# A gated DeltaNet layer: the first chunk of every head without the work on its zero state

## What was changed

In the first chunk of an even unit the state is zero. There, the two products with it are left out, and so are the memset of the state, the residual and the scaling of the product with q; semaphores are raised in their place. The triangular product reads the scaled v itself, and the new state and the chunk's output are plain copies out of their banks. The state is now counted four times for each unit instead of five. All other chunks keep their instructions, apart from a semaphore raised by VectorE in the odd units, which is gone.

```diff
 TensorE
                 for c in range(NCH):
-                    passed(pe, "state_done", u, c + 1)
+                    fresh = par == 0 and c == 0
                     if c == 0:
                         passed(pe, "v_scaled", u, 4)
-                    nc.tensor.matmul(bank[2][:, 0:DV], cvk[:, par, c * P:(c + 1) * P], state[:, :],
-                                     start=True, stop=True).then_inc(S["ks_done"], 1)
-                    passed(pe, "og_done", u, max(c - 1, 0))
-                    passed(pe, "qs_scaled", u, c)
-                    nc.tensor.matmul(bank[3][:, 0:DV], cvq[:, par, c * P:(c + 1) * P], state[:, :],
-                                     start=True, stop=True).then_inc(S["qs_done"], 1)
+                    if fresh:
+                        pe.sem_inc(S["ks_done"], 1)
+                        pe.sem_inc(S["qs_done"], 1)
+                    else:
+                        passed(pe, "state_done", u, c)
+                        ...
                     fill(in_chunk[c][0])
                     if c == 0:
                         passed(pe, "merge_d_out", u, 3)
-                    passed(pe, "r_done", u, c + 1)
-                    nc.tensor.matmul(bank[4][:, 0:DV], u_fin[:, c, :], r_rhs, start=True, stop=True
-                                     ).then_inc(S["x_done"], 1)
+                    if not fresh:
+                        passed(pe, "r_done", u, c + 1)
+                    nc.tensor.matmul(bank[4][:, 0:DV], u_fin[:, c, :], vt[:, 0, :] if fresh else r_rhs,
+                                     start=True, stop=True).then_inc(S["x_done"], 1)
 ScalarE
-                    scale_q(u, c)
+                    if par == 0 and c == 0:
+                        act.sem_inc(S["qs_scaled"], 1)
+                    else:
+                        scale_q(u, c)
 VectorE
-                if par == 0:
-                    passed(dve, "qs_done", u, 0)
-                    nc.vector.memset(state[:, :], 0.0).then_inc(S["state_done"], 1)
-                else:
-                    dve.sem_inc(S["state_done"], 1)
                 for c in range(NCH):
-                    ...
-                    stt(out=r_rhs, in0=bank[2][:, 0:DV], scalar=neg_egc[:, u, c:c + 1], in1=vt[:, c, :],
-                        op0=ALU.mult, op1=ALU.add).then_inc(S["r_done"], 1)
+                    fresh = par == 0 and c == 0
+                    if fresh:
+                        dve.sem_inc(S["r_done"], 1)
+                    else:
+                        ...
                     passed(dve, "kv_done", u, c + 1)
+                    if fresh:
+                        passed(dve, "qs_done", u, 0)
+                        nc.vector.tensor_copy(state[:, :], bank[4][:, DV:2 * DV]).then_inc(S["state_done"], 1)
+                    else:
+                        ...
+                    if fresh:
+                        nc.vector.tensor_copy(o_raw[:, 0, :], bank[5][:, 0:DV]).then_inc(S["o_done"], 1)
+                    else:
+                        ...
```

More of the change, by code:

```diff
@@ L161, in build @@
             ks_done=4, qs_done=4, r_done=4, qs_scaled=4, x_done=4, x_out=4,
-            kv_done=4, av_done=4, state_done=5, o_done=4, o_squared=4, o_step=4, o_pow=4,
+            kv_done=4, av_done=4, state_done=4, o_done=4, o_squared=4, o_step=4, o_pow=4,
             o_turned=4, og_done=4, og_hi_done=4, og_lo_done=4, out_done=4, y_added=4,
@@ L531, in body @@
                 for c in range(NCH):
-                    passed(pe, "state_done", u, c + 1)
+                    fresh = par == 0 and c == 0
                     if c == 0:
                         passed(pe, "v_scaled", u, 4)
-                    nc.tensor.matmul(bank[2][:, 0:DV], cvk[:, par, c * P:(c + 1) * P], state[:, :],
-                                     start=True, stop=True).then_inc(S["ks_done"], 1)
-                    passed(pe, "og_done", u, max(c - 1, 0))
-                    passed(pe, "qs_scaled", u, c)
-                    nc.tensor.matmul(bank[3][:, 0:DV], cvq[:, par, c * P:(c + 1) * P], state[:, :],
-                                     start=True, stop=True).then_inc(S["qs_done"], 1)
+                    if fresh:
[3 more added lines that the diff above has]
+                        passed(pe, "state_done", u, c)
+                        nc.tensor.matmul(bank[2][:, 0:DV], cvk[:, par, c * P:(c + 1) * P], state[:, :],
+                                         start=True, stop=True).then_inc(S["ks_done"], 1)
+                        passed(pe, "og_done", u, max(c - 1, 0))
+                        passed(pe, "qs_scaled", u, c)
+                        nc.tensor.matmul(bank[3][:, 0:DV], cvq[:, par, c * P:(c + 1) * P], state[:, :],
+                                         start=True, stop=True).then_inc(S["qs_done"], 1)
                     if c >= 2:
@@ L1093, in body @@
                     make_n(u + 1, other)
-                if par == 0:
-                    passed(dve, "qs_done", u, 0)
-                    nc.vector.memset(state[:, :], 0.0).then_inc(S["state_done"], 1)
-                else:
-                    dve.sem_inc(S["state_done"], 1)
-                for c in range(NCH):
-                    passed(dve, "ks_done", u, c + 1)
-                    passed(dve, "v_scaled", u, c + 1)
-                    passed(dve, "x_done", u, c)
-                    stt(out=r_rhs, in0=bank[2][:, 0:DV], scalar=neg_egc[:, u, c:c + 1], in1=vt[:, c, :],
-                        op0=ALU.mult, op1=ALU.add).then_inc(S["r_done"], 1)
+                for c in range(NCH):
+                    fresh = par == 0 and c == 0
+                    if fresh:
+                        dve.sem_inc(S["r_done"], 1)
+                    else:
+                        passed(dve, "ks_done", u, c + 1)
+                        passed(dve, "v_scaled", u, c + 1)
+                        passed(dve, "x_done", u, c)
+                        stt(out=r_rhs, in0=bank[2][:, 0:DV], scalar=neg_egc[:, u, c:c + 1], in1=vt[:, c, :],
+                            op0=ALU.mult, op1=ALU.add).then_inc(S["r_done"], 1)
                     if c == 0:
@@ L1119, in body @@
                     passed(dve, "kv_done", u, c + 1)
-                    passed(dve, "qs_done", u, c + 1)
-                    stt(out=state[:, :], in0=state[:, :], scalar=e_gl[:, u, c:c + 1], in1=bank[4][:, DV:2 * DV],
-                        op0=ALU.mult, op1=ALU.add).then_inc(S["state_done"], 1)
+                    if fresh:
+                        passed(dve, "qs_done", u, 0)
+                        nc.vector.tensor_copy(state[:, :], bank[4][:, DV:2 * DV]).then_inc(S["state_done"], 1)
+                    else:
+                        passed(dve, "qs_done", u, c + 1)
+                        stt(out=state[:, :], in0=state[:, :], scalar=e_gl[:, u, c:c + 1], in1=bank[4][:, DV:2 * DV],
+                            op0=ALU.mult, op1=ALU.add).then_inc(S["state_done"], 1)
                     passed(dve, "av_done", u, c + 1)
-                    passed(dve, "qs_scaled", u, c + 1)
                     passed(dve, "o_turned", u, c - 1)
                     passed(dve, "o_squared", u, c - 1)
-                    nc.vector.tensor_tensor(o_raw[:, c % 2, :], bank[5][:, 0:DV], qss, ALU.add
-                                            ).then_inc(S["o_done"], 1)
+                    if fresh:
+                        nc.vector.tensor_copy(o_raw[:, 0, :], bank[5][:, 0:DV]).then_inc(S["o_done"], 1)
+                    else:
+                        passed(dve, "qs_scaled", u, c + 1)
+                        nc.vector.tensor_tensor(o_raw[:, c % 2, :], bank[5][:, 0:DV], qss, ALU.add
+                                                ).then_inc(S["o_done"], 1)
                     if c >= 2:
```

## What the kernel has to compute

```python
def step(S, inp):
    q_c, a_c, u_c, w_c, k_c, gl_c = inp
    v_new = u_c - jnp.einsum('bhck,bhkv->bhcv', w_c, S)
    o_c = jnp.einsum('bhck,bhkv->bhcv', q_c, S) + jnp.einsum('bhij,bhjv->bhiv', a_c, v_new)
    S = S * gl_c[..., None, None] + jnp.einsum('bhck,bhcv->bhkv', k_c, v_new)
    return S, o_c
...
S0 = jnp.zeros((bsz, H, dk, dv), jnp.float32)
_, o = lax.scan(step, S0, xs)
```

## Where the time went without the edit

| | |
|---|---|
| median of 3 runs | 1222.18 us (1219.55 to 1223.29) |
| the profiled execution | 1221.72 us, its span 1219.9 us |
| busy: TensorE, VectorE, GpSimd, ScalarE | 1110.8, 846.3, 588.8, 451.5 us |
| chain that ended last: TensorE, GpSimd, VectorE, issue | 63%, 11%, 11%, 10% of the span |
| TensorE idle ahead of projection matmuls (L403) until w_lo (L1340) | 10.2 us in 10 waits |
| TensorE idle ahead of the product with the state (L535), until the state (L1121) | 15.9 us in 17 waits |
| mean granted TensorE clock | 0.983 of full |

### One profiled run, no edit

One profiled execution on the slowest core, in us unless ns is written; L12 is line 12 of the kernel. 1 busy time (PEld: TensorE's weight loads), 2 busy tenths in 40 slices (PEclk: granted clock), 3 DMA queues, 4 the chain that ended last, 5 costly groups with the idle time before them and its releaser, 6 DMA issues.

```text
span 1219.9 us, 19507 instructions
## 1 busy us (share of the span) xinstructions
PE 1110.8 (91%) x5628; PEld 908.8 (75%) x5628; DVE 846.3 (69%) x1888; ACT 451.5 (37%) x1038; POOL 588.8 (48%) x819
## 2 busy tenths in 40 slices
PE   3887899999999999999999999999999999999984
PEld 3775678777887778777787778787787777887763
DVE  4776685876758585776758586685858777585835
ACT  4641433343242433334343433324243333334333
POOL 2354544475344734465344744456343843456413
PEclk9898999999999999999999999999999999999988
DMA  9921312213122321123121321213212222213002
GB/s 311 317 61 55 79 40 62 57 52 80 40 61 56 80 55 48 51 69 81 39 62 39 82 69 35 62 46 89 56 49 52 63 69 54 62 39 96 21 35 121
DMA packets 150753, 88.30 MB, mean 72 GB/s; under 512 B 29446, under 2 KB 145320, under 8 KB 150696
## 3 DMA queue, kind: packets, MB, share of 16 engines
q1 hardware_dynamic: 150696, 87.73, 26.2%
HBM read 78.28 MB, written 9.44 MB: 72 GB/s over the span
## 4 chain that ended last, share of the span: by engine, by line
PE 63%; POOL 11%; DVE 11%; issue 10%; ACT 3%; DMA 1%; DVEq 1%; SPq 0%; ACTq 0%; POOLq 0%
PE bank L403 29%; PE bank L503 15%; POOL w_lo L1340 4%; DVE work L927 4%; POOL wo_lo L1347 4%; DVE y L960 3%; PE bank L547 2%; PE bank L557 2%; PE bank L463 2%; PE bank L560 2%; PE bank L585 1%; PE bank L535 1%; PE bank L539 1%; POOL w_raw L1354 1%; PE bank L488 1%
## 5 line engine op out<-in xcount | busy, mean ns | idle before, releaser
L1340 POOL TENSOR_TENSOR w_lo<-w_raw,w_hi 128x256 fp32r<-128x256 f32 x384 | 321.5, 867 | 284.8 <-ACT w_hi L682 284.8
L403 PE MATMUL bank<-h_hi,w_hi 128*128 128x512 f32 x760 | 311.6, 410 | 10.2 <-POOL w_lo L1340 10.2
L403 PE MATMUL bank<-h_hi,w_lo 128*128 128x512 f32 x760 | 309.3, 407 | 0.0
L403 PE MATMUL bank<-h_lo,w_hi 128*128 128x512 f32 x760 | 308.4, 406 | 0.0
L927 DVE SCALAR_TENSOR_TENSOR work<-pre,cw,work 128x512 f32<-128x512 f32 x192 | 174.1, 907 | 15.4 <-DVE work L924 5.4
L403 PEld LDWEIGHTS bank<-h_hi,w_hi 128*128 128x128 f32 x760 | 143.3, 189 | 41.3 <-POOL w_lo L1340 14.0
L403 PEld LDWEIGHTS bank<-h_hi,w_lo 128*128 128x128 f32 x760 | 143.2, 188 | 29.7 <-issue 0.2
L403 PEld LDWEIGHTS bank<-h_lo,w_hi 128*128 128x128 f32 x760 | 143.4, 189 | 28.2 <-issue 0.2
L1390 POOL TENSOR_TENSOR og_lo<-work,og_hi 128x256 fp32r<-128x256 f32 x64 | 47.1, 736 | 220.9 <-ACT og_hi L742 220.9
L708 ACT ACTIVATE work<-work 128x512 f32<-128x512 f32 x64 | 40.4, 631 | 285.3 <-DVE pre L937 137.7
L503 PE MATMUL bank<-wo_hi,og_hi 128*128 128x512 f32 x256 | 113.2, 442 | 16.3 <-DVE y L960 16.3
(11 more groups left out here) (176 smaller groups left out, 1869.8 us busy)
## 6 DMA issues: line engine op xcount, KB each, us to landing
w_raw<-in_gdn_w_in SPq DMA_DIRECT2D x96, 512.0 KB, 4.0
work<-in_ada_w SPq DMA_DIRECT2D x8, 1024.0 KB, 9.7
w_raw<-in_gdn_w_out SPq DMA_DIRECT2D x16, 512.0 KB, 3.3
y<-in_x SPq DMA_DIRECT2D x8, 512.0 KB, 9.1
work<-in_ada_w SPq DMA_DIRECT2D x8, 512.0 KB, 5.5
n_dram<-work SPq DMA_DIRECT2D x16, 256.0 KB, 3.4
out<-y SPq DMA_DIRECT2D x8, 512.0 KB, 2.6
t_dram<-work SPq DMA_DIRECT2D x16, 64.0 KB, 1.6
```

The lines of the kernel that those rows point to most:

```text
L403: mm = nc.tensor.matmul(bank[m % 2][:, :], w[:, m % 2, k, :], h[:, k, half, :], start=(r == 0), stop=(r == MM - 1))
L1340: i = nc.gpsimd.tensor_tensor(w_lo[:, k % 2, j:j + 2, :], w_raw_k[:, k % 2, j:j + 2, :], w_hi[:, k % 2, j:j + 2, :].bitcast(F32), ALU.subt ...
```

## A guess before measuring

The prediction took GpSimd's making of w_lo, which TensorE waits for, to bound the kernel. With a path gain of 8 x 0, copies' savings covered and no clock cost, it forecast 1221.8 us, range 1217.5 to 1226.0 us.

## Timing with the edit

Change in run time: +0.55%.

The changed kernel takes 1226.93 us as the median of 8 runs (1225.47 to 1231.98), the kernel before 1220.99 us as the median of 8 runs (1218.72 to 1223.29). The ratio is 1.0055 with a 95% interval of 1.0037 to 1.0072: the kernel became slower, by about 6 us, with less work in it. The profiled execution took 1229.67 us with a span of 1227.9 us.

A forecast was written before the change was run, and what follows sets the result against it.

The forecast's parts named there:

- The removed products save nothing: Even unit's first chunk: TensorE arrives 0.88 us earlier and waits 0.88 us longer for GpSimd's w_lo; gain 8 x 0.
- The time of the w_lo pieces: GpSimd chain up to 278.5 us: two w_lo pieces of 1.25 us and two of 1.42 us.
- GpSimd's work does not depend on the two products: Even unit's first chunk: without the products w_lo comes no earlier, so the product reading v directly starts where it did.
- The SiLU may move beside GpSimd and cost 0.5 us a head: VectorE's SiLU moves from 277.92 to about 275 us; if GpSimd loses 0.5 us a head, 1226 us; slower: chance 0.12.
- The longer pause should not cost clock: TensorE's pause before w_lo: full pace came back at once after a 1.44 us pause, so no clock loss.
- Copies instead of scaled sums: First chunk's state and output: copies at most 0.1 to 0.2 us shorter, covered by TensorE's fills.

## Review

### Why the prediction was wrong

The forecast was 1221.8 us and no change, in a range up to 1226.0 us; measured were 1226.9 us, against 1221.0 us before.

**The main cause.** In the first chunk of each even unit (the first half of a head), VectorE no longer waits for TensorE's product to make the residual, so that its next instruction, the SiLU of a gate tile, starts 3 us earlier, measured from TensorE's transposes of v ahead of the chunk. There it runs beside GpSimd's subtractions for the output weights, which are on the critical path: GpSimd goes on to make w_lo, and TensorE stands still until it is there. Four subtractions take 3.28 us instead of 2.83, in seven of the eight heads of the profiled execution. With the SiLU held until w_lo was made, and nothing else altered, the changed kernel went from 1226.9 to 1222.7 us. The kernel before, with only its SiLU moved that much earlier, went from 1220.5 to 1224.4 us. So about 4 of the 6 us are the collision; seven heads of 0.45 us, and eight heads of 0.50 us in the kernel before with its SiLU moved, are 3.2 and 4.0 us.

**The second cause, shown in size but not in place.** Leaving out 0.88 us of products on TensorE only lengthened its pause, which together with the collision grew from about 0.8 to 2.0 us and more. Two dummy products in the place of the real ones brought the changed kernel from 1226.9 to 1225.2 us, and with the SiLU held, from 1222.7 to 1221.2 us: 1.5 to 1.8 us, the same way twice, each with intervals that overlap. With them the granted clock rose. As the mean over a kernel's runs it was 0.982 in the two kernels with the products left out and 0.984 to 0.985 in the four that have them. Among the 25 runs of the kernel before, the span falls by 0.56 us for each 0.001 of granted clock; by this estimate the differences of the two pairs (0.9820 to 0.9844, and 0.9818 to 0.9854 with the SiLU held) are worth 1.3 and 2.0 us, about what the dummy products gave.

That the clock fell because of the longer pauses is seen at two of them and argued for the rest. In the changed kernel it fell from 1.00 to 0.51 right behind a pause of 2.01 us in the fourth head, and to 0.50 behind one of 2.07 us in the eighth; behind the five others, of 2.00 to 2.24 us, it stayed at 1.00. With the SiLU held, it stayed at 1.00 behind all seven pauses of 0.95 to 1.81 us, and this kernel was still 2.1 us slower than the kernel before. Its profiled execution had lost 2.7 us against that of before by the end of the second head's pause, and 2.2 us by the end of the eighth head's, so that it lost nothing between them. A rival stays open there: the stretch of half clock that begins at 128 us lasted until about 138 us in the profiled executions of both kernels without the products, and until 131 or 132 us in those of the kernel before and of the kernel before with its SiLU early; the two kernels with dummy products have it from 106 to 123 us instead. With one profile of each kernel, chance and the change cannot be told apart.

Point by point:

- *The removed products save nothing, since TensorE waits for GpSimd's w_lo behind them.* Right. With the SiLU held the pause is 1.64 us in place of 0.85, close to the 0.88 us that was saved, and the kernel is not faster. The time of the w_lo pieces was misread on the way, as two of 1.25 and two of 1.42 us; these are the times of two pieces together, about 0.7 us each, and the step does not hang on it.
- *GpSimd's work does not depend on the two products.* This is the step that failed. No semaphore ties them, but the products held VectorE back through the residual, and VectorE's place in time sets how long GpSimd's subtractions take.
- *The SiLU may move beside GpSimd and cost 0.5 us a head, which gives 1226 us.* This was named as the strongest way to slower, with a chance of 0.12. Mechanism and size were right (0.45 to 0.50 us), and the weight was wrong. That 1226 us is so near to the measured 1226.9 us is in part chance: with the collision alone the changed kernel took 1225.2 us, and the rest is the clock, which this sum left out. The trace of before had the evidence: the one head with a pause of 1.44 us instead of 0.7 to 0.85 has a SiLU that started 0.04 us ahead of a w_lo piece, which then took 1.23 us instead of 0.73, while in a head of the common kind the SiLU came second and took 1.12 us where its median is 0.68 us.
- *The longer pause should not cost clock, as the pace was full behind a pause of 1.44 us.* This step failed too. The pauses became 2.0 to 2.2 us, and one harmless pause of 1.44 us said nothing of these: two of the seven were followed by half clock. The clock term was set to 0, and putting two products back was worth 1.5 to 1.8 us; with them the time was inside the range. How much of it arose at the pauses is open, as said above.
- *Copies instead of scaled sums are too short a gain to be seen.* Borne out: with the SiLU held and the products in place, the ratio to the kernel before is 1.0002 (0.9993 to 1.0011).

The Trainium skill, "SBUF — State Buffer", section "SBUF: two separate sides", states that VectorE and GpSimd share a pair of SBUF ports, which is locked for a whole instruction by whichever starts first, a VectorE instruction with two SBUF inputs against a GpSimd one that reads SBUF among them. The traces agree on who pays: GpSimd's piece took 1.17 to 1.24 us in place of 0.73 where the SiLU was first, the SiLU 1.08 to 1.23 us in place of 0.68 where GpSimd was.

The Trainium skill, "TensorE: Matmul & The Clock Gate", section "What's actually happening", states that the clock has just two levels and that activity holds the higher one. The trace agrees on the levels, with a granted clock of 1.00 ahead of one pause and 0.51 right behind it.

### What to carry to other kernels

Work removed ahead of a wait that another engine ends gives nothing, and it releases what stood behind it in its own queues: look at what each of those engines will do next, and beside whom. A SiLU with both inputs in SBUF beside a GpSimd subtraction makes the later one of the two longer, so the order that lets the engine off the path pay is worth a deliberate wait. A removed stretch of TensorE work that turns into a pause can cost clock as well. Dummy products in the hole won 1.5 to 1.8 us here; to move a useful fill into it instead was not tried.

### What the runs showed of the hardware that was not expected

- Two dummy products of 0.88 us for each head, computing nothing that is used, made the kernel 1.5 to 1.8 us faster, with a mean granted clock of 0.984 to 0.985 in place of 0.982.
- Pauses of nearly one length differ in what follows: behind those of 2.01 and 2.07 us the granted clock was half, behind one of 2.24 us it was full.
- The SiLU and the subtraction are not slowed in proportion. Of two that overlap, the one that starts first keeps its length and the other (0.68 or 0.73 us alone) grows by 0.4 to 0.55 us, and in one head a start of the SiLU 0.04 us ahead was enough to make GpSimd pay.
- The start-up differs where the instructions are the same: a stretch of half clock from 128 us on ended at about 132 us in the profiled execution of the kernel before and at about 138 us in that of the changed kernel, ahead of everything that was changed, and moved all that follows by 3.1 us.
